# Last layer of a decoder trunk: six more weight slabs in fp32, low rows folded ahead, projection computed first, two more slots

### Which function is being tuned?

```python
for i in range(DEPTH):                     # DEPTH = 2, D_MODEL = 1024, D_FF = 2816
    ff1 = swiglu(x, ffn_w_gate[i, 0], ffn_w_up[i, 0], ffn_w_down[i, 0])
    x = layer_norm(ALPHA * x + 0.5 * ff1, ln_g[i, 0], ln_b[i, 0])
    # layer 0: sliding-window attention and chunked spatial gating; layer 1:
    gate_b, gate_c, z = jnp.split(x @ w_in, 3, axis=-1)
    zp = jnp.pad(gate_c * z, ((0, 0), (CONV_WIDTH - 1, 0), (0, 0)))
    y = sum(conv_w[t] * zp[:, t:t + s] for t in range(CONV_WIDTH))
    mix = (gate_b * y) @ w_out
    x = layer_norm(ALPHA * x + mix, ln_g[i, 1], ln_b[i, 1])
    ff2 = swiglu(x, ffn_w_gate[i, 1], ffn_w_up[i, 1], ffn_w_down[i, 1])
    x = layer_norm(ALPHA * x + 0.5 * ff2, ln_g[i, 2], ln_b[i, 2])
    x = x + (p[i] @ ple_w_proj[i]) * jax.nn.sigmoid(x @ ple_w_gate[i])
```

### What does the change do?

In the last layer six more slabs are multiplied as fp32, without a split: the last two of the mixer's output product, the first slab of jobs 1, 4 and 7 of the last up block, and the last slab of the down block. The low rows of the mixer's and the down block's sums are copied and folded in by TensorE ahead of those last slabs; the sums of the norms are then read from the banks. The projection of the embedding is loaded, split and multiplied ahead of and within the norm that follows the mixer, and kept in SBUF. The transposes of the last up block alternate between two banks. x of the first layer's first part gives its room to two more slots once the mixer of layer 0 has used it. Fewer warm products are issued.

```diff
+WHOLE_JOBS = (1, 4, 7)
 RAW = 12
-GROWN = 3
+GROWN, LATE = 3, 2
...
+    LATE_AT = FIRST["mix_out", 0] + 1
+    SLOT, SLOT_AFTER, SLOT_LOAD = plan_slots(N_SLABS, [(GROWN_AT, RAW + s) for s in range(GROWN)] +
+                                             [(LATE_AT, RAW + GROWN + s) for s in range(LATE)])
...
     DIRECT = {FIRST["q", 0], FIRST["up", 0, 1], FIRST["ple_gate", 0], FIRST["up", 1, 0], FIRST["conv_in", 1],
-              FIRST["mix_out", 0] + 1}
+              FIRST["mix_out", 1] + 2, FIRST["mix_out", 1] + 3, FIRST["down", 1, 1] + FT // 2 - 1,
+              FIRST["mix_out", 0] + 1,
+              *(FIRST["up", 1, 1] + 2 * j for j in WHOLE_JOBS)}
...
+    def ahead(n):
+        return SPLIT[min(PARTS[n] + RING, len(SPLIT)) - 1]
...
+        for s in range(LATE):
+            add_slot(x_at + s * 4 * SLAB)
+        late_x = nc.alloc_sbuf_tensor_at("late_x", [P, DT, MAIN], F32, offset=padded(x_at + LATE * 4 * SLAB))
...
-        fold, whole = conv_c, conv_cz
+        last_inner = conv_y[:, 0:2, 0:OWN]
...
+        PACKED_UP_BANK, PACKED_TURN_BANK = (0, 1, 2), (7, 4)
+        FIRST_DOWN_BANKS, DOWN_BANKS = {"E": (4, 5), "M": (6, 7)}, {"M": (1, 3), "L": (1, 3), "O": (3, 5)}
...
-        IDLE_BANK, BETWEEN_TURNS, AFTER_TURN, WARM_START = 0, 3, 14, 26
-        BEFORE_TURN = {(0, 1): 19, (0, 2): 1, (1, 0): 19, (1, 1): 38, (1, 2): 20}
+        IDLE_BANK, BETWEEN_TURNS, WARM_START = 0, 3, 26
+        AFTER_TURN = {(1, 1): 3, (1, 2): 14}
+        BEFORE_TURN = {(0, 1): 19, (0, 2): 1, (1, 0): 19, (1, 1): 6, (1, 2): 19}
...
+            pool.wait_ge(conv_ready, 2)
+            nc.gpsimd.tensor_tensor(zero_r[:, :], ident, ident, ALU.subtract).then_inc(zero_ready, 1)
...
-                    nc.scalar.activation(dst, src, ACT.Copy).then_inc(inner_hi, 1)
+                    nc.scalar.activation(dst if j < FJOBS - 1 else last_inner, src, ACT.Copy).then_inc(inner_hi, 1)
+                for h in range(QUADS):
+                    act.wait_ge(slab_used, FIRST["ple_proj", 1] + 1)
+                    nc.scalar.activation(ple_t[0:OWN, h * HALF:(h + 1) * HALF], bank[PLE_BANKS[1][h]][0:OWN, :],
+                                         ACT.Copy).then_inc(kept_ready, 1)
                 for j in range(FJOBS + 1):
                     if j > 0:
                         copy_low(j - 1)
-                    split_to(n0 + 2 * j + 3)
+                    split_to(ahead(n0 + 2 * j - 1))
                     if j > 0:
                         silu(j - 1)
                     if j > 1:
                         inner_high(j - 2)
-                    split_to(n0 + 2 * j + 4)
+                    split_to(ahead(n0 + 2 * j))
                 split_to(FIRST["down", layer, half] + 4)
...
+                    low_last = last - (2 if which == 1 else 1)
+                    for h, (signal, count) in enumerate(((low_summed, which), (slab_used, low_last + 1))):
                         act.wait_ge(signal, count)
-                        nc.scalar.activation(fold[0:OWN, h * HALF:(h + 1) * HALF], bank[banks[g][h]][OWN:2 * OWN, :],
-                                             ACT.Copy).then_inc(low_copied, 1)
+                        nc.scalar.activation(low_rows[:, h, :], bank[banks[g][h]][:, :], ACT.Copy).then_inc(low_copied, 1)
+                    split_to(last + (4 if which == 1 else 2))
...
-                split_to(out + 2)
-                high(1)
+                split_to(out + 3)
                 warm(ACT.Sqrt)
...
-                inner_low(FJOBS - 1)
...
+                split_to(last + ((3 if which == 1 else 1) if g == "O" else 3 if which == 2 else 2))
 
                 def whole_sums(h):
 
-                    if g == "O":
-                        dve.wait_ge(low_copied, QUADS * PACKED.index((layer, which)) + h + 1)
-                        link(nc.vector.tensor_tensor(sums(g, banks, h), bank[banks[g][h]][0:OWN, :],
-                                                     fold[0:OWN, h * HALF:(h + 1) * HALF], ALU.add))
-                    elif h == 0:
+                    if h == 0:
...
-                    normalise(0, HALF).then_inc(normed_ready[g][0], 2)
-                    if which == 2:
-                        split_to(last + 2)
-                    dve.wait_ge(x_turned[g], 3 * i + 2)
+                    for p in range(2):
+                        normalise(p * QUARTER, QUARTER).then_inc(normed_ready[g][0], 1)
+                    dve.wait_ge(x_turned[g], 3 * i + 1)
                     scale_tile(0)
                     scale_tile(1).then_inc(xT_ready[g][0], 2)
+                    dve.wait_ge(x_turned[g], 3 * i + 2)
                     scale_tile(2)
                     pair_high(0)
                     scale_tile(3).then_inc(xT_ready[g][0], 2)
                     pair_low(0)
                     pair_high(1)
                     pair_low(1)
-                    split_to(last + (3 if which == 2 else 2))
+                    split_to(last + 4 - which)
...
-                    dve.wait_ge(conv_hi, h + 1)
-                    low(pack_lo[:, k, :], y[:, :, HALO:MAIN], pack_hi[:, k, :], conv_lo)
+                    if h == 0:
+                        dve.wait_ge(conv_hi, 1)
+                        low(pack_lo[:, k, :], y[:, :, HALO:MAIN], pack_hi[:, k, :], conv_lo)
...
+            def whole_x_slab(n, b):
+                pe.wait_ge(loaded[SLOT[n]], 16 * SLOT_LOAD[n])
+                pe.wait_ge(hi_ready, PARTS[n + 1])
+                nc.tensor.matmul(bank[b][:, :], zero_r[:, :], w_hi[:, ring(n + 1), 0:HALF], start=True, stop=False)
+                for k in range(PER):
+                    last = nc.tensor.matmul(bank[b][0:OWN, :], cols(x, k, "O"), raw[SLOT[n]][:, k * HALF:(k + 1) * HALF],
+                                            start=False, stop=False)
+                last.then_inc(slab_used, 1)
...
+                        last.then_inc(low_summed, 1)
+                last.then_inc(slab_used, 1)
+            def whole_slab(n, own, banks, folded, final):
+                pe.wait_ge(loaded[SLOT[n]], 16 * SLOT_LOAD[n])
+                for h in range(QUADS):
+                    if folded is not None:
+                        pe.wait_ge(low_copied, QUADS * folded + h + 1)
+                        nc.tensor.matmul(bank[banks[h]][0:OWN, :], ident_r[:, OWN:2 * OWN], low_rows[:, h, :],
+                                         start=False, stop=False, skip_group_check=True)
+                    for kk in range(2):
+                        c = slice(kk * D + h * HALF, kk * D + (h + 1) * HALF)
+                        last = nc.tensor.matmul(bank[banks[h]][0:OWN, :], own(kk), raw[SLOT[n]][:, c], start=False,
+                                                stop=final and kk == 1, skip_group_check=True)
+                    if final and h == 0:
                         last.then_inc(half_summed, 1)
...
-                    if j >= 1:
-                        pe.wait_ge(inner_lo, count + j)
+                    if j == 1:
+                        pe.wait_ge(kept_ready, QUADS)
+                    if j >= 2:
+                        pe.wait_ge(inner_lo, count + j - 1)
...
+                    if j in WHOLE_JOBS:
+                        whole_x_slab(n0 + 2 * j, PACKED_UP_BANK[j % 3])
+                    else:
+                        packed_x_slab(n0 + 2 * j, 0, PACKED_UP_BANK[j % 3], refresh if j == 0 else None)
                     if j > 0:
                         make_whole(j - 1)
                     if j > 1:
                         turn_inner(j - 2)
                     packed_x_slab(n0 + 2 * j + 1, 1, PACKED_UP_BANK[j % 3], refresh if j == 0 else None)
-                for d in range(FT // 2):
+                slabs = FT // 2 - 1
+                for d in range(slabs):
                     pe.wait_ge(inner_lo, count + d + 1)
-                    packed_slab(down0 + d, d, FT // 2, DOWN_BANKS["O"])
+                    packed_slab(down0 + d, d, slabs, DOWN_BANKS["O"])
                     if d == 0:
                         make_whole(FJOBS - 1)
                         turn_inner(FJOBS - 2)
                         add_packed_x(DOWN_BANKS["O"])
                     if d == 2:
                         turn_inner(FJOBS - 1)
+                pe.wait_ge(inner_hi, count + FJOBS)
+                whole_slab(down0 + slabs, lambda kk: last_inner[:, kk, :], DOWN_BANKS["O"], 1, True)
...
+                    if between is not None:
+                        between()
+                    keep_warm(AFTER_TURN[layer, which])
...
-                for d in range(4):
-                    packed_slab(out + d, d, 4, OUT_BANKS[1])
+                pe.wait_ge(conv_lo, 1)
+                for d in range(2):
+                    packed_slab(out + d, d, 2, OUT_BANKS[1])
                     if d == 0:
                         turn_b(1)
                         add_x({"O": OUT_BANKS[1]}, "O")
+                pe.wait_ge(conv_ready, 2)
+                for d in (2, 3):
```

(70 more changed lines are left out.)

126 lines of the change are left out of this document (63 added, 63 removed).

### Where does the old version spend its time?

The page is one execution under the profiler, slowest core; times in us unless marked ns, Lnnn a source line. Parts: engine busy times, 40 slices in busy tenths (PEclk is TensorE's granted clock), DMA queues, the critical chain, the costliest instruction groups (busy, mean ns, idle before and its releaser), DMA issues.

```text
span 604.2 us, 7972 instructions; the slowest of 8 cores (601.7 to 604.2 us)
## 1 busy us (share of the span) xinstructions
PE 579.8 (96%) x3135; PEld 425.3 (70%) x3135; DVE 482.5 (80%) x523; ACT 410.6 (68%) x484; POOL 5.7 (1%) x13
## 2 busy tenths in 40 slices
PE   8999999999999999999999999999999988888996
PEld 8999999999977756655655455656565575555563
DVE  2778877764369877898987798899679999899895
ACT  4765666643358776767775767767667579799774
POOL 1002000000000000000000000000000000000000
PEclk9999999999999999999999999999999999799999
DMA  8999999965679558999999999999999999999940
GB/s 237 324 291 323 329 326 337 310 221 218 218 239 342 186 192 270 321 328 341 335 338 339 332 326 348 334 335 344 320 327 346 339 337 346 316 335 346 338 170 19
DMA packets 27254, 180.10 MB, mean 298 GB/s; under 512 B 4813, under 2 KB 5135, under 8 KB 5585
## 3 DMA queue, kind: packets, MB, share of 16 engines
q1 hardware_dynamic: 27217, 179.59, 88.8%
HBM read 179.31 MB, written 0.26 MB: 297 GB/s over the span
## 4 chain that ended last, share of the span: by engine, by line
PE 71%; DVE 17%; ACT 8%; DMA 3%; issue 1%; SPq 0%; ACTq 0%; DVEq 0%
DVE w_lo L793 13%; PE bank L1242 13%; PE bank L1244 12%; PE bank L1243 12%; PE bank L1479 11%; ACT w_hi L468 5%; PE bank L1481 5%; PE bank L1431 5%; DMA raw<-weights 3%; PE bank L1433 2%; PE bank L1548 2%; PE bank L1379 2%; PE bank L1251 1%; PE bank L1327 1%; PE bank L1324 1%
## 5 line engine op out<-in xcount | busy, mean ns | idle before, releaser
L793 DVE TENSOR_TENSOR w_lo<-raw,w_hi 128x2048 fp32r<-128x2048 f32 x161 | 364.1, 2286 | 40.4 <-ACT w_hi L468 39.4
L468 ACT ACTIVATE w_hi<-raw 128x2048 fp32r<-128x2048 f32 x161 | 302.8, 1908 | 13.3 <-PE bank L1244 8.9
L1242 PE MATMUL bank<-w_hi,x_parts 128*66 128x512 f32 (+3 forms) x268 | 106.5, 397 | 1.0 <-DVE w_lo L793 0.9
L1479 PE MATMUL bank<-x_parts,w_hi 128*128 128x388 f32 x352 | 103.3, 364 | 0.7 <-DVE w_lo L797 0.5
L1244 PE MATMUL bank<-w_hi,x_parts 128*66 128x512 f32 (+3 forms) x268 | 103.7, 387 | 0.0
L1243 PE MATMUL bank<-w_lo,x_parts 128*66 128x512 f32 (+3 forms) x268 | 103.7, 387 | 0.0
L1481 PE MATMUL bank<-x_parts,w_lo 128*128 128x194 f32 x352 | 89.3, 254 | 0.0
L1479 PEld LDWEIGHTS bank<-x_parts,w_hi 128*128 128x128 f32 x352 | 66.4, 189 | 1.3 <-issue 0.7
L1481 PEld LDWEIGHTS bank<-x_parts,w_lo 128*128 128x128 f32 x352 | 67.3, 191 | 0.0
L1242 PEld LDWEIGHTS bank<-w_hi,x_parts 128*66 128x66 f32 (+1 forms) x268 | 37.5, 140 | 25.2 <-DVE w_lo L793 3.0
L1244 PEld LDWEIGHTS bank<-w_hi,x_parts 128*66 128x66 f32 (+1 forms) x268 | 37.3, 139 | 23.4
(11 more groups left out here) (191 smaller groups left out, 593.4 us busy)
## 6 DMA issues: line engine op xcount, KB each, us to landing
raw<-weights SPq DMA_DIRECT2D x169, 1024.0 KB, 16.8
x<-xT SPq DMA_DIRECT2D x1, 776.0 KB, 5.9
sgu_gain<-sgu_gb SPq DMA_DIRECT2D x1, 512.0 KB
spatial_E<-sgu_wT SPq DMA_DIRECT2D x1, 264.0 KB
outT<-x SPq DMA_DIRECT2D x2, 128.0 KB, 2.0
spatial_M<-sgu_wT SPq DMA_DIRECT2D x1, 136.1 KB
p_raw<-pT SPq DMA_DIRECT2D x1, 132.0 KB
cst<-consts SPq DMA_DIRECT2D x1, 68.0 KB
```

The source lines that it names most:

```text
L468: nc.scalar.activation(w_hi[:, ring(n), :], raw[SLOT[n]][:, :], ACT.Copy).then_inc(hi_ready, 1)
L793: nc.vector.tensor_tensor(w_lo[SLOT[n]][:, :], raw[SLOT[n]][:, :], w_hi[:, s, :].bitcast(F32), ALU.subtract).then_inc(lo_ready, 1)
L1242: nc.tensor.matmul(out, a_hi, w_hi[:, ring(n), c], start=start, stop=False)
L1479: nc.tensor.matmul(bank[b][:, 0:2 * WIN], w_hi[:, f % RING, c], x_parts[:, k, :, :].rearrange("p s t -> p (s t)"), start=(k == 0), stop=False)
```

### What were the times without the change?

| what | before |
|---|---|
| time, median of 3 runs | 605.32 us (604.79 to 605.79) |
| profiled execution: time, span of its slowest core | 606.03 us, 604.2 us |
| TensorE matmul busy | 579.8 us, 96% |
| VectorE busy | 482.5 us, 80% |
| ScalarE busy | 410.6 us, 68% |
| weights queue | 179.59 MB, 88.8% of 16 engines |

### Faster or slower?

Change in run time: -0.61%.

| | before | after |
|---|---|---|
| time, median of 7 runs | 605.31 us | 603.37 us |
| ratio to the kernel before | | 0.9939, interval 0.9923 to 0.9956 |
| profiled execution: time, span of its slowest core | 606.03 us, 604.2 us | 603.37 us, 601.5 us |
| mean span of the 8 cores | 603.2 us | 598.6 us |

The ratio stands for about 601.6 us (605.31 x 0.9939), 3.7 us less than before. Forecast were 596.3 us and a range of 592.5 to 600.8. The direction is right, the size is not.

The account below looks back on a forecast made before the run. The last up block was taken as bound by a transpose-and-split loop, with TensorE its limit after the change. Terms 6.5 + 0.4 + 0.7 + 1.6 = 9.2 us took 605.3 to 596.1; predicted 596.3 us, between 592.5 and 600.8.

Parts of the forecast that it names:

- The direction and the gate: Whole kernel: faster, chance 0.92; nothing expected ahead of the last mixer's end, and gate slabs stay paced by the last splits.
- The last up block, 6.5 us less: Last up block: second transpose bank opens the 5.1 us loop per job; about 60 us becomes some 53.5, TensorE the limit.
- The fp32 slabs in the block: Last up block: three fp32 slabs take 6.6 us off VectorE and, with the zeroing product, add about 5.3 to TensorE.
- The fp32 slabs at the ends, 1.5 us each, and the norms: Mixer and down ends: fp32 slabs cost TensorE 1.5 us each; net 0.4 less at first norm, 0.7 and 1.6 at last.
- The sum: Whole kernel: 6.5 + 0.4 + 0.7 + 1.6 = 9.2 us less, 605.3 becomes 596.1; the last line predicts 596.3.

### Why was the prediction wrong in size?

**The main cause of the measured gain** is the second transpose bank. With all slabs of the last up block split, the block took 59.70 us with one bank and 55.91 with two, 3.8 less. Of these, 2.5 come once, at the second transpose, which with one bank holds TensorE idle for 2.62 us; after it a job (two slabs) takes 4.93 us instead of 5.10. **What ate part of it** are the three fp32 slabs in that block, which cost 1.27 us instead of giving anything. The ends give 0.9 us together: the products of the mixer's end and of the down block grew by 2.17 and 2.07 us, and the norms behind them shrank by 2.02 and 3.13. From the mixer to the end 4.35 us are gained per core, and the kernel's time shows 3.7.

- *The direction and the gate.* It was forecast that nothing changes ahead of the last mixer, and nothing after the last norm. Measured: no difference in pace ahead, and -0.10 us in the gate stage. Right. Without the two more slots the up, down and norm stretches stayed within 0.02 us.
- *The last up block, 6.5 us less.* This is the step that failed: the block gave 3.34. The mechanism was named rightly, a loop of transpose, ScalarE split, VectorE split and low part of 5.1 us, which the second bank opens; with one bank put back the loop was again in the chain of waits. Both lengths were wrong. The block before was taken as 60 us, read from core 1. To the first product of the down block it was 58.87 us on that core, with 6.8 us at half clock in it (TensorE granted 1.2 GHz instead of 2.4), and 56.8 on the four cores without a half-clock stretch: 3.2 us less than the forecast's base, 2.1 of them the clock of one core. The block after was summed up as TensorE's work alone, 53.5 us; to the same point it took 54.75, as the fp32 slabs cost more than forecast and ScalarE's late first splits make TensorE wait. Moving two copies behind the first splits gave back 0.71 us. Part of the 3.34 is luck, too: 0.57 is the half clock of four cores before (60.52 in the mean of eight, 59.95 without), and no run shows that the change removed it.
- *The fp32 slabs in the block.* They were counted as 6.6 us off VectorE against 5.3 on TensorE. Measured were 2.13 us a slab on TensorE, 6.4 in all, and the conclusion, that they help to reach the shorter block, is wrong. With all slabs split VectorE needs 4.94 us a job, with three in fp32 TensorE needs 4.91 in the mean. Splitting all three again made the block 1.27 us *shorter*. The loss is at the start: with the fp32 slab of the second job ahead of it, the first transpose came 2.20 us later into the block, and the nine jobs behind it, with the other two fp32 slabs, took 0.9 less.
- *The fp32 slabs at the ends, 1.5 us each, and the norms.* Forecast were 0.4 us less for the mixer's end with its norm, and 2.3 for the down block's end with its norm. Measured: +0.15 (2.17 - 2.02) and -1.06 (2.07 - 3.13). The mixer's two slabs cost 2.17 us together and not 3.0, and its norm gave back less than forecast. That pair still isn't what ate the gain: with both slabs split again, the low rows summed behind them and the projection left ahead of the norm, products and norm took 34.96 us instead of 31.42. Before, with split slabs and without the projection, it was 31.26; so the forecast put no price on the projection there, and fp32 slabs and fold had to pay for it. At the down end the fp32 slab with its folds occupies TensorE for 4.5 us (572.71 to 577.21 on core 1), where a split slab had taken 2.2 with its wait, which fits the 2.07 measured and not 1.5. That end wasn't taken apart: how much of the 3.13 us of its norm is the projection and how much the sums is open.
- *The slowest core.* The forecast spoke of one typical core. The mean span fell by 4.6 us, but the time is that of the slowest, and in three of the four runs that count it was the same core, 1 to 3 us behind the next. In the profiled one it had 6.8 us at half clock in the first layer, which cost it 2.3; the others have no trace. The kernel before had such a stretch too, on core 0 in its profiled execution, but that core had been 1.2 us ahead of the median, and others were later, so it hid. No run shows that the change causes it; why the same core is last three times out of four is open.
- *The sum.* The forecast's own terms give 48.4 + 5.3 = 53.7 us for the block and 605.3 - 9.2 = 596.1 in all, where it wrote 53.5 and, in its last line, 596.3. That is small against the miss.

A VectorE split of 2048 elements takes 2.29 us in every kernel here, and two of them with the gate's product and the low part of the tile make the 4.94 us of a job with all slabs split. (By the Trainium skill, "VectorE: DVE Perf Modes", section on the TRN2 errata, an fp32 tensor_tensor add takes (N+151)/0.96 ns, 2291 for 2048; the trace agrees with 2287, here for a subtraction.) An fp32 product with 512 columns takes 0.90 us (four products of a slab in 3.58), and one in fp32r 0.23 from start to start. (By the Trainium skill, "FP8 and Floating Point Precision", section "TensorE Precision Notes", true fp32 takes four passes through the array; the trace agrees, with 3.9.)

### What carries over to other kernels?

When one step is opened and another engine is relieved in the same change, make the square of four kernels: here the opened loop carried the gain of the block, and the relief only moved the limit from VectorE (4.94 us a job) to TensorE (4.91), at a cost of 1.27 us. Look at the start of a block apart from its pace: 2.5 of the 3.8 us of the second bank came once, at the second transpose, and the fp32 slab that lay ahead of the first one cost 2.2. Before you take a stretch's length as the base of a forecast, compare it on all cores: core 1, from which the base was read, was longer there by 2.1 us of its own. And a gain that every core has isn't the kernel's gain until no single straggler is left.

### What did the runs show of the hardware?

In the last up block of the kernel before, TensorE waits 2.6 us for the second transpose on every core. On core 1 a stretch at half clock began within this wait, on cores 3, 6 and 7 one began 1.1 to 1.6 us after it, and on cores 0, 2, 4 and 5 none did. Core 1 (first fence) and core 2 (second), before, at the same times of their spans:

```profile
508.00:515.00 7.00, 4.40 (x19) 2.62 (x19) 7.00 (x6) 5.63 (x7) 0.00 (x0) 0.96 0.98 346
515.00:522.00 7.00, 7.00 (x19) 4.37 (x19) 5.35 (x5) 4.48 (x4) 0.00 (x0) 0.56 1.01 312
```

```profile
508.00:515.00 7.00, 5.07 (x21) 2.89 (x20) 7.00 (x6) 6.55 (x7) 0.00 (x0) 1.00 1.02 346
515.00:522.00 7.00, 5.52 (x25) 3.73 (x26) 6.92 (x7) 5.46 (x7) 0.00 (x0) 1.00 0.99 320
```

The same code got 2.4 GHz on one core and 1.2 on another. It cost less than it looks: 6.8 us at half clock made the block 2.1 us longer, 3.4 us made it 0.8 longer, while half of the time at half clock would be 3.4 and 1.7. TensorE had idle time to lose there, as the loop through VectorE set the pace. After the change no core had such a stretch in this block. In the first norm of layer 0, 6.8 us at half clock cost core 7 of the changed kernel 2.3 us, and the same length cost core 0 of the kernel before 2.2 against core 1, though TensorE was busy for 8.70 of the 9.00 us ahead of it on core 7.
